# Weight blocks of 1 MB stored as two gapless runs of 4 KB rows instead of 128 spaced rows of 8 KB

## What was changed

The host cuts every 1 MB block of the two streams into two runs of 512 KB: first the first 4 KB of all 128 rows, then their second 4 KB, without gaps. A transfer still brings one block into the same slot, with the same bytes at the same place; its source is now read as 128 x 2 rows of 4 KB, the two rows of one partition 512 KB apart. The last block's two transfers each read one gapless run. The other inputs, the order of the blocks and the work of the engines stay.

```diff
--- before.py
+++ after.py
@@ -49,7 +49,6 @@
 FIRST_HEADS = 3
 FIRST_W = (GH + FIRST_HEADS) * P + RANK
 SLOT = 2048
-PITCH = SLOT + 192
 HALF = SLOT // 2
 RING = 5
 MORE = 3
@@ -475,10 +474,10 @@
     def block_source(item):
         what, i = item
         if what == "ada":
-            return w_ada_t[i][:, 0:SLOT], SLOT
+            return w_ada_t[i], SLOT
         if i < KT // 2:
             return w_first[i], 2 * FIRST_W
-        return w_stream[i - KT // 2][:, 0:SLOT], SLOT
+        return w_stream[i - KT // 2], SLOT
 
     def freed(item):
 
@@ -541,12 +540,16 @@
                 elif SLOTS[n] >= RING:
                     sp.wait_ge(S["y_step"], 8)
                 source, size = block_source(item)
-                if n < len(RING_BLOCKS) - 1:
-                    sp.dma_start(ring[SLOTS[n]][:, 0:size], source).then_inc(landed[SLOTS[n]], 16)
+                slot = ring[SLOTS[n]]
+                if size < SLOT:
+                    sp.dma_start(slot[:, 0:size], source).then_inc(landed[SLOTS[n]], 16)
+                elif n < len(RING_BLOCKS) - 1:
+                    sp.dma_start(slot[:].rearrange("p (a f) -> p a f", a=2), source.rearrange("a p f -> p a f"))\
+                        .then_inc(landed[SLOTS[n]], 16)
                 else:
 
-                    sp.dma_start(ring[SLOTS[n]][:, 0:HALF], source[:, 0:HALF]).then_inc(landed[SLOTS[n]], 16)
-                    sp.dma_start(ring[SLOTS[n]][:, HALF:SLOT], source[:, HALF:SLOT]).then_inc(S["last_in"], 16)
+                    sp.dma_start(slot[:, 0:HALF], source[0]).then_inc(landed[SLOTS[n]], 16)
+                    sp.dma_start(slot[:, HALF:SLOT], source[1]).then_inc(S["last_in"], 16)
 
             for c in range(2):
                 cols = slice(c * T, (c + 1) * T)
@@ -1493,11 +1496,9 @@
     f32 = np.float32
     x, w_ada, w_in, w_out, w_up, w_down = (np.asarray(a) for a in (x, w_ada, w_in, w_out, w_up, w_down))
 
-    def spaced(blocks):
-
-        out = np.zeros(blocks.shape[:2] + (PITCH,), f32)
-        out[:, :, 0:SLOT] = blocks
-        return out
+    def halved(blocks):
+
+        return np.ascontiguousarray(blocks.reshape(-1, P, 2, HALF).transpose(0, 2, 1, 3))
 
     def tiles(w):
 
@@ -1539,9 +1540,9 @@
     for what, i, n in streamed:
         w_stream[at:at + n // 2] = unit(what, i).reshape(P, n // 2, 2, HALF).transpose(1, 0, 2, 3)
         at += n // 2
-    w_stream = spaced(w_stream.reshape(-1, P, SLOT))
-
-    w_ada_t = spaced(w_ada[0].T.reshape(6 * KT, P, D))
+    w_stream = halved(w_stream)
+
+    w_ada_t = halved(w_ada[0].T)
     w_gate = np.concatenate([np.asarray(w_gla_gate)[0], np.asarray(b_gla_gate)[0][None]])
 
     def columns(v):
```

## The program it belongs to

```python
mod = silu(c) @ w_ada + b_ada                    # w_ada: 2048 x 12288
sh1, sc1, g1, sh2, sc2, g2 = split(mod, 6)
u = x * (1 + sc1) + sh1
y = token_mixer(u, ...)                          # u @ w_in, linear and dilated attention, @ w_out
x = layer_norm(ALPHA * x + (1 + g1) * y)
u = x * (1 + sc2) + sh2
h = u @ w_up                                     # 2048 x 11264, then a causal conv of width 3
y = (silu(g) * a) @ w_down                       # 5632 x 2048
x = layer_norm(ALPHA * x + (1 + g2) * y)
```

## The kernel as it stood

| what | value |
|---|---|
| timed, median of 3 | 980.23 us (971.68 to 997.45) |
| profiled execution, slowest core (its span) | 971.9 us; the eight cores 963.6 to 971.9 us |
| TensorE, VectorE, ScalarE busy | 88%, 87%, 60% of the span |
| moved by DMA | 317.89 MB, mean 327 GB/s |
| packets | 46,778, of them 9,856 under 8 KB |
| queue of SyncE | 45,074 packets, 311.32 MB, 94.4% of 16 engines' span |
| `ring<-w_stream`, `ring<-w_ada_t`, `more<-w_stream` | 140, 96, 48 transfers of 1,024 KB; 15.4, 12.2, 20.9 us from issue to landing |

### Its profile

One profiled execution on the slowest core, in us unless ns is written; L12 is line 12 of the kernel. 1 busy time (PEld: TensorE's weight loads), 2 busy tenths in 40 slices (PEclk: granted clock), 3 DMA queues, 4 the chain that ended last, 5 costly groups with the idle time before them and its releaser, 6 DMA issues.

```text
span 971.9 us, 10749 instructions; the slowest of 8 cores (963.6 to 971.9 us)
## 1 busy us (share of the span) xinstructions
PE 851.3 (88%) x3834; PEld 563.1 (58%) x3834; DVE 847.5 (87%) x1086; ACT 578.5 (60%) x828; POOL 11.4 (1%) x7
## 2 busy tenths in 40 slices
PE   2767879999798889989999789998987999989986
PEld 1545656787455457878875456555544555545553
DVE  6888888778989999988989889988989988879887
ACT  1311212544454555647776599877876877978773
POOL 0000000000000000000000000000004000000000
PEclk9988777788799999999999989999999999999999
DMA  9999999996999999999999999999999999999993
GB/s 278 328 327 334 339 335 340 339 334 214 325 346 342 329 328 335 329 347 342 335 336 341 343 332 342 343 337 337 339 342 335 342 339 346 343 332 343 344 335 107
DMA packets 46778, 317.89 MB, mean 327 GB/s; under 512 B 5283, under 2 KB 5605, under 8 KB 9856
## 3 DMA queue, kind: packets, MB, share of 16 engines
q1 hardware_dynamic: 45074, 311.32, 94.4%
q10 hardware_dynamic: 1651, 5.89, 2.0%
HBM read 316.40 MB, written 0.52 MB: 326 GB/s over the span
## 4 chain that ended last, share of the span: by engine, by line
DMA 45%; DVE 29%; PE 16%; ACT 5%; issue 4%; SPq 0%; DVEq 0%; ACTq 0%
DMA ring<-w_stream 25%; PE ps L1156 16%; DVE wL L851 12%; DMA ring<-w_ada_t 11%; DMA more<-w_stream 9%; DVE ring L859 7%; DVE wLmore L851 4%; ACT wH L594 3%; ACT u2f L796 1%; DVE wsum L1001 0%; DVE kA L954 0%; DVE uL L906 0%; DVE zL L1035 0%; DVE tmp L950 0%; DVE yc L1133 0%
## 5 line engine op out<-in xcount | busy, mean ns | idle before, releaser
L851 DVE TENSOR_TENSOR wL<-ring,wH 128x1024 fp32r<-128x1024 f32 (+1 forms) x230 | 269.2, 1212 | 68.9 <-ACT wH L594 68.0
L594 ACT ACTIVATE wH<-ring 128x1024 fp32r<-128x1024 f32 (+1 forms) x230 | 231.0, 1045 | 130.1 <-DMA ring<-w_stream 101.0
L859 DVE CUSTOM_DVE_ANT_0 ring<-ring,csil 128x2048 f32<-128x2048 f32 x96 | 218.2, 2286 | 13.4 <-DMA ring<-w_ada_t 12.3
L1156 PE MATMUL ps<-uH,wH 128*128 128x512 f32 x208 | 94.9, 456 | 45.3 <-DVE uL L906 24.6
L1156 PE MATMUL ps<-uH,wL 128*128 128x512 f32 x208 | 93.0, 447 | 0.0
L1156 PE MATMUL ps<-uL,wH 128*128 128x512 f32 x208 | 92.7, 446 | 0.0
L851 DVE TENSOR_TENSOR wLmore<-ring,wHmore 128x1024 fp32r<-128x1024 f32 x68 | 85.2, 1301 | 6.9 <-ACT wHmore L594 6.4
L1156 PEld LDWEIGHTS ps<-uH,wH 128*128 128x128 f32 x208 | 45.3, 218 | 64.8 <-issue 31.3
L851 DVE TENSOR_TENSOR wLmore<-more,wHmore 128x1024 fp32r<-128x1024 f32 x64 | 75.1, 1220 | 6.0 <-ACT wHmore L594 5.9
L597 ACT ACTIVATE uH<-tmp,mod 128x512 fp32r<-128x512 f32 x16 | 11.6, 723 | 114.3 <-DVE tmp L901 114.3
L1156 PE MATMUL ps<-wHmore,u2H 128*66 128x512 f32 x176 | 72.1, 409 | 6.1 <-DVE wLmore L851 6.1
(11 more groups left out here) (218 smaller groups left out, 1489.4 us busy)
## 6 DMA issues: line engine op xcount, KB each, us to landing
ring<-w_stream SPq DMA_DIRECT2D x140, 1024.0 KB, 15.4
ring<-w_ada_t SPq DMA_DIRECT2D x96, 1024.0 KB, 12.2
more<-w_stream SPq DMA_DIRECT2D x48, 1024.0 KB, 20.9
ring<-w_first SPq DMA_DIRECT2D x8, 912.0 KB, 13.8
xk<-x_t SPq DMA_DIRECT2D x16, 256.0 KB, 13.7
xn<-x_nat ACTq DMA_DIRECT2D x4, 1024.0 KB, 11.2
ring<-w_stream SPq DMA_DIRECT2D x2, 512.0 KB, 19.5
out<-outf SPq DMA_DIRECT2D x2, 256.0 KB, 2.1
```

The source lines that it names most:

```text
L594: A_(split_half(i)[0][:, 0:size], raw, ACT.Copy).then_inc(S["w_hi"], 1)
L851: V.tensor_tensor(lo[:, 0:size], raw, hi[:, 0:size].bitcast(F32), ALU.subtract)\
L859: V.tensor_tensor_reduce(out=slot[:], in0=slot[:], in1=csil[:], scale=1.0, scalar=0.0, op0=ALU.mult, op1=ALU.add, accum_out=mod[:, i:i + 1])\
L1156: return nc.tensor.matmul(out_, lhsT, rhs, start=first, stop=last, skip_group_check=True)
```

## Expected

The weight stream, by the rate at which queued bytes arrive, was taken to bound the kernel. Packets costing at most 15 us and a gapless-memory gain nearly balanced: 972 us less some 5 gave 967 us, range 940 to 1000.

## On the chip

Change in run time: +1.6%.

| | before | after |
|---|---|---|
| timed, median | 975.95 us (969.38 to 997.45, 4 runs) | 989.75 us (985.87 to 999.04, 4 runs) |
| ratio of after to before | | 1.0159, 95% interval 1.0081 to 1.0237 |
| profiled execution, cores | 963.6 to 971.9 us | 974.3 to 991.6 us |

The account below looks back on a forecast made before the run.

Parts of the forecast that it names:

- what bounds the kernel: From 720 to 940 us: DMA engines always busy at 340 GB/s, seven blocks queued, only the arrival rate of bytes counts.
- the 840 us that the forecast counted at full share: Time the weight stream runs at full DMA share; each per cent of rate was worth about 8 us of it.
- The price of the packets: In the weight stream: about 6 ns per extra packet, at most 36,352 x 6.5 ns / 16 = 15 us.
- two stretches of the trace before: 100 to 150 us, 47.2 us per MB at 172 packets; 600 to 700 us, 46.9 us at 137.
- the gain set against it: In the weight stream: gapless memory might serve a few per cent faster; VectorE's slack would let 3% through.
- The way named for the other side: Stream falls 2%, 988 us, by full packet cost or evenly spaced rows meeting in memory; slower by over 2%: 0.28.
- the 6.5 assumed: Nanoseconds per extra packet in the weight stream, used for the 15 us limit and the slower case.

## Review

### Why the forecast of a slight gain was wrong

The forecast was 967 us, 5 us less than before; the measured ratio is 1.0159 (1.0081 to 1.0237), some 15 us more.

**The main cause is the number of packets.** The weight stream sets the end, and the change cuts its 284 full blocks into 36,352 more packets, a packet being what a DMA engine moves at a time. A packet takes about 9 ns beyond its bytes: the median packet takes 309 ns for 8,192 bytes, 159 for 4,096 and 84 for 2,048, and one of 4 bytes takes 9. With 16 engines that alone is 36,352 x 9 / 16 = 20 us. With only the packets doubled, each spaced row in two pieces and no gapless memory, the kernel took 1.0269 of the time before; with four pieces 1.067 (one execution), where 65.7 us for 109,056 extra packets make 9.6 ns each. In the steady stretch from 600 to 700 us core 0 moved 338 GB/s with pieces of 8 KB, 334 after the change, and 313 with pieces of 2 KB.

**The forecast was right on what bounds the kernel.** It said that the queue is always full and only the rate of the stream counts. After the change the DMA share from 720 to 940 us is still 1.00, the rate 334 GB/s for 340, and no engine took the place of the stream there. From 600 to 700 us all eight cores moved 338 or 339 GB/s before and 334 or 335 after. At a rate lower by 339 / 334 - 1 = 1.5% the 840 us that the forecast counted at full share (the trace before has 820 us at a share of 0.99 or 1.00) become 12 to 13 us longer, most of what was measured.

**The price of the packets was nearly right, but it was no upper bound.** The forecast compared two stretches of the trace before, got 6 to 7 ns for one more packet, called that near the noise, and put 15 us as the most that it could cost. The whole change cost about that, which is partly luck: the fixed time of the packets alone comes to 20 us, and some 5 us came back in a way that the forecast did not have. And two stretches that differ by 34 packets in a MB give no bound: with pieces side by side the cost was 11.7 ns a packet (26.6 us x 16 / 36,352). A better reading was to be had in the trace before: its 320 packets of 4,096 bytes and 2,771 of 2,048 already have medians of 159 and 84 ns beside the 309 ns of 8,192 bytes, which gives the 9 ns at once.

**The step that failed is the gain set against it.** The forecast let gapless memory serve a few per cent faster, with no row that priced it, and let this outweigh the 15 us of the packets by 5 us, so the gain had to be some 20 us. With the gaps alone taken out and the packets left at 8 KB the kernel took 1.0004 (0.9977 to 1.0030) of the time before: the gain is 2 us at the most, by that interval. With 256 bytes put between the 4 KB rows of the changed kernel it took 1.0155 of the time before, and 1.0142 without them, and the intervals overlap. A guess without a row was weighed against a term with one, and it decided the sign.

**The way named for the other side was the one that happened.** The forecast's strongest way to a slower kernel was the full price of the packets, or evenly spaced rows that meet in the same parts of the memory, a stream 2% slower and 988 us. The first half is what the runs showed, with 9 ns for the 6.5 assumed; the stream fell by 1.5%. The second half was not seen: gapless rows of 8 KB, at an even 8,192 bytes, cost nothing.

**What stays open** is why the change costs 15 us and not the 20 us of the packets. The traces show where the difference lies: for 8,192 bytes the packets take on average 383.8 ns before and 390.5 after, 6.7 ns more and not 9, as the time above the median got 2.3 ns shorter; 36,352 x 6.7 / 16 = 15 us. With the pieces side by side in a row it got 3.0 ns longer, 12.0 ns in all, and 36,352 x 12.0 / 16 = 27 us, beside 26.6 measured. These averages are from one profiled execution each, and the one without gaps between rows of 8 KB gave 385.0. With the packets doubled, pieces far apart in two runs cost 1.0142 without gaps and 1.0155 with 256 bytes between the rows, whose intervals overlap, but pieces side by side in a row 1.0269. So about 1% goes with the order in which the pieces lie in memory, and not with the gaps. How it comes about no run here shows, and the two orders were measured on different chips, each beside the kernel before.

The Trainium skill, "DMA: Bandwidth & Descriptors", section "Why small descriptors are slow (HBM only)", gives each packet a fixed overhead of about three cycles inside the engine. The traces here agree that there is a fixed part, and put it at 9 ns. The Trainium skill, "DMA: Bandwidth & Descriptors", section "Specifications", has 512 bytes as the smallest transfer at line rate; in this case pieces of 2 KB ran at 313 GB/s in a stretch where pieces of 8 KB ran at 338, so the measurement decides. The Trainium skill, "DMA: Bandwidth & Descriptors", section "Latency and other measured facts", warns of row pitches at large powers of two, measured from 512 KiB on; no run here has such a row pitch, and between pitches of 8,192 and 8,960 bytes no difference was measured. What lies 512 KiB apart after the change is the two rows of one partition, and with 557,056 bytes between their starts the kernel took 1.0155 of the time before instead of 1.0142.

### What to carry to other kernels

Where queued transfers set the time, count the packets as well as the bytes: read the time of a packet at two or three sizes from the trace, take the part that does not shrink with the size, and multiply it by the packets that a change adds. Keep the rows of a transfer as long as the destination allows, and put no gain from a tidier layout into a sum unless some row or run shows one.

### What the runs showed of the hardware

The packet's fixed 9 ns is the same for gapless rows, spaced rows and two runs: the median of 4,096 bytes is 159 ns in all four kernels with such packets. The mean lies well above it, 195 to 198 ns, and that extra time is nearly the same per byte for pieces of 8, 4 and 2 KB (72 to 79 ns for 8,192 bytes). All eight cores run at almost one rate in the steady stretch, 338 or 339 GB/s before; shorter pieces lower it on all of them alike, to 313 to 316 with 2 KB.
